# Mixer input projections as products of rounded parts and residues

## The edit

The input projections of both layers (`MIX_SEQ`: 13 slabs a layer, 50 quarters) become split products. The rows are split once a layer: the high part goes into the place of `xn`, the residue overwrites `hT`. Of the four slab slots three hold raw slabs during the mixers, and the fourth holds a ring of four high quarters; the residue of a quarter overwrites its raw values in place. `highs` (ScalarE) and `lows` (VectorE) are called at fixed points of the mixers' code. Three RWKV scratch tiles move, the small `dt` product runs with its loops exchanged, and the merge copies the rows' parts where it computed them before.

```diff
+MIX_SEQ = [("xbc", 0), ("xbc", 1), ("z",), ("rqk", 0), ("rqk", 1), ("rv",), ("rg",), ("lora",), ("rwk",), ("rwr",),
+           ("rwv",), ("gate", 0, 0), ("gate", 0, 1)]
+BY_ROWS = ("z", "rv", "rg", "gate")
+MIX_SLOTS = 3
+
+
+def mix_quarters():
+
+    return [(m, q) for m, key in enumerate(MIX_SEQ) for q in range(2 if key[0] == "lora" else 4)]
+
+
+MIX_Q = mix_quarters()
+NX = len(MIX_Q)
+
+Q_MIX = (0, NX + NM + len(DENSE_SEQ))
+Q_MERGE = (NX, 2 * NX + NM + len(DENSE_SEQ))
+Q_DENSE = NX + NM
...
+        def twice(name, cols):
+
+            with nc.sbuf_tensor(name, [P, cols], F32) as plainly:
+                pass
+            return plainly, sb(name + "_r", cols, F32R)
+
+        xn, xn_r = twice("xn", TT * D)
+        hT, hT_r = twice("hT", KT * T)
+        slab, slab_r = twice("slab", SLOTS * KT * W)
+        xn = xn[:, :].rearrange("p (t d) -> p t d", t=TT)
+        hT = hT[:, :].rearrange("p (k t) -> p k t", k=KT)
+        slab = slab[:, :].rearrange("p (s n) -> p s n", s=SLOTS)
+        slab_r = slab_r[:, :].rearrange("p (s n) -> p s n", s=SLOTS)
+        m_h = xn_r[:, :].rearrange("p (k t) -> p k t", k=KT)
+        m_l = hT_r[:, :].rearrange("p (k t) -> p k t", k=KT)
...
-        w_y = xn[:, 0, 0:512]
-        w_t = xn[:, 0, 512:1024]
-        w_o = xn[:, 1, :].rearrange("p (t n) -> p t n", t=TT)
+        w_y = area(68, 512)
+        w_t = area(56, 512)
+        w_o = yT[:, 0].rearrange("p c t -> p (c t)").rearrange("p (t n) -> p t n", t=TT)
...
-        def use_slab(pe, key):
+        slabs, spent_by, slot_of, fills_of = [], {}, [], []
+
+        def use_slab(key):
+
             n = len(slabs)
             slabs.append(key)
-            pe.wait_ge(sem(f"slab{n % SLOTS}"), 16 * (n // SLOTS + 1))
-            return slab[:, n % SLOTS, :]
+            mixing = key[:1] + key[2:] in MIX_SEQ
+            before = slot_of[-1] if slot_of else -1
+            slot = (before + 1) % (MIX_SLOTS if mixing else SLOTS)
+            slot_of.append(slot)
+            fills_of.append(slot_of.count(slot))
+            return n
+
+        def slab_in(eng, n):
+
+            eng.wait_ge(sem(f"slab{slot_of[n]}"), 16 * fills_of[n])
+
+        def mix_slab(l, m):
+
+            return next(i for i, key in enumerate(slabs) if key == (MIX_SEQ[m][0], l) + MIX_SEQ[m][1:])
+
+        def mix_raw(l, n, where_to):
+
+            m, q = MIX_Q[n - Q_MIX[l]]
+            cols = 256 if MIX_SEQ[m][0] == "lora" else W
+            s = where_to[:, slot_of[mix_slab(l, m)], 0:KT * cols].rearrange("p (k n) -> p k n", k=KT)
+            return s[:, 2 * q:2 * q + 2, :] if MIX_SEQ[m][0] in BY_ROWS else s[:, :, q * P:(q + 1) * P]
+
+        def mix_high(l, n):
+
+            m, _ = MIX_Q[n - Q_MIX[l]]
+            a = slab_r[:, SLOTS - 1, (n % RING) * QUARTER:(n % RING + 1) * QUARTER]
+            return a.rearrange("p (k n) -> p k n", k=2 if MIX_SEQ[m][0] in BY_ROWS else KT)
...
-            def channel_pair(b, w, c0):
-
+            def mixed(l):
+
+                n = Q_MIX[l] + mixed_at[0]
+                mixed_at[0] += 1
+                return n
+
+            def channel_tile(b, l, i):
+
+                n = mixed(l)
+                hi, lo = mix_high(l, n), mix_raw(l, n, slab_r)
+                out = b[:, i * T:(i + 1) * T]
+                if n == Q_MIX[l]:
+                    need(pe, "hx", l, 4)
+                    need(pe, "q_hi", 0, n + 1)
+                    for k in range(KT):
+                        mm(out, hi[:, k, :], m_h[:, k, :], start=k == 0, stop=False)
+                    need(pe, "q_lo", 0, n + 1)
+                    for k in range(KT):
+                        mm(out, lo[:, k, :], m_h[:, k, :], start=False, stop=False)
+                    for k in range(KT):
+                        if k % 2 == 0:
+                            need(pe, "hl", l, k // 2 + 1)
+                        m = mm(out, hi[:, k, :], m_l[:, k, :], start=False, stop=k == KT - 1)
+                else:
+                    need(pe, "q_lo", 0, n + 1)
+                    for k in range(KT):
+                        mm(out, hi[:, k, :], m_h[:, k, :], start=k == 0, stop=False)
+                        mm(out, hi[:, k, :], m_l[:, k, :], start=False, stop=False)
+                        m = mm(out, lo[:, k, :], m_h[:, k, :], start=False, stop=k == KT - 1)
+                up(m, "q_used")
+                return n
+
+            def row_quarter(b, l, n, q, tt):
+
+                need(pe, "q_lo", 0, n + 1)
+                hi, lo = mix_high(l, n), mix_raw(l, n, slab_r)
+                ts = slice(tt * P, (tt + 1) * P)
+                for k in range(2):
+                    kt = 2 * q + k
+                    mm(b[:, :], m_h[:, kt, ts], hi[:, k, :], start=kt == 0, stop=False)
+                    mm(b[:, :], m_l[:, kt, ts], hi[:, k, :], start=False, stop=False)
+                    m = mm(b[:, :], m_h[:, kt, ts], lo[:, k, :], start=False, stop=kt == KT - 1)
+                return m
+
+            def mix_spent(n_slab, n):
+
+                spent_by[n_slab] = ("q_used", n + 1)
+
+            def pair(l, name, sig, k):
+
+                b = open_bank(pe, "G", name, sig, l, k)
                 for i in range(2):
-                    for k in range(KT):
-                        m = mm(b[:, i * T:(i + 1) * T], w[:, k, c0 + i * P:c0 + (i + 1) * P], hT[:, k, :],
-                               start=k == 0, stop=k == KT - 1)
-                return m
-
-            def token_tile(b, w, tt):
-                for k in range(KT):
-                    m = mm(b[:, :], hT[:, k, tt * P:(tt + 1) * P], w[:, k, :], start=k == 0, stop=k == KT - 1)
-                return m
-
-            def view(s, cols=W):
-                return s[:, 0:KT * cols].rearrange("p (k n) -> p k n", k=KT)
+                    n = channel_tile(b, l, i)
+                full_once_used(name, n)
+                return n
 
             def pairs(l, key, jobs):
-                w = view(use_slab(pe, key), 256 if len(jobs) == 1 else W)
-                for n, (name, sig, k) in enumerate(jobs):
-                    b = open_bank(pe, "G", name, sig, l, k)
-                    full(channel_pair(b, w, 2 * P * n), name)
-                spent(len(slabs) - 1, name)
+                n_slab = use_slab(key)
+                for name, sig, k in jobs:
+                    n = pair(l, name, sig, k)
+                mix_spent(n_slab, n)
...
             def tiles(l, key, names, sig, k0):
-                w = view(use_slab(pe, key))
-                for tt in range(TT):
-                    b = open_bank(pe, "G", names[tt], sig, l, k0 + tt + 1)
-                    full(token_tile(b, w, tt), names[tt])
-                spent(len(slabs) - 1, names[-1])
+                n_slab = use_slab(key)
+                bs = [open_bank(pe, "G", names[tt], sig, l, k0 + tt + 1) for tt in range(TT)]
+                for q in range(4):
+                    n = mixed(l)
+                    for tt in range(TT):
+                        m = row_quarter(bs[tt], l, n, q, tt)
+                    up(m, "q_used")
+                for name in names:
+                    full_once_used(name, n)
+                mix_spent(n_slab, n)
...
-                for tt in range(TT):
-                    for k in range(KT):
-                        need(pe, "hT", 2 * l, k // 2 + 1)
+                for k in range(KT):
+                    need(pe, "hT", 2 * l, k // 2 + 1)
+                    for tt in range(TT):
                         m = mm(b[:, 8 * tt:8 * tt + 8], hT[:, k, tt * P:(tt + 1) * P], wdt[:, k, :],
-                               start=k == 0, stop=k == KT - 1)
+                               start=k == 0 and tt == 0, stop=k == KT - 1, skip_group_check=True)
                 full(m, ("dt", l))
...
+                n0, name = Q_MIX[l] + mixed_at[0], ("gate", l, i, half, tt)
+                b = open_bank(pe, "G", name, "gsig", l, 4 * i + 2 * half + tt + 1)
+                for q in range(4):
+                    m = row_quarter(b, l, n0 + q, q, tt)
+                    if tt:
+                        up(m, "q_used")
+                if tt:
+                    full_once_used(name, n0 + 3)
+                    mixed_at[0] += 4
+                    mix_spent(half_used[0], n0 + 3)
+                else:
+                    full(m, name)
...
+                slot = slot_of[n]
+                before = [i for i in range(n) if slot_of[i] == slot]
+                if before:
+                    name, value = spent_by[before[-1]]
                     sp.wait_ge(sem(name), value)
+                if slot == SLOTS - 1 and slabs[n][0] in ("gate", "branch", "out"):
+
+                    sp.wait_ge(sem("q_used"), Q_MERGE[slabs[n][1]])
                 s, k, c = src(key)
-                sp.dma_start(slab[:, n % SLOTS, 0:k * c].rearrange("p (k n) -> p k n", k=k), s)\
-                    .then_inc(sem(f"slab{n % SLOTS}"), 16)
+                sp.dma_start(slab[:, slot, 0:k * c].rearrange("p (k n) -> p k n", k=k), s)\
```

(133 more changed lines are left out.)

5 lines of the change are left out of this document (removed).

## The program it belongs to

```python
for layer in range(DEPTH):                       # DEPTH = 2
    h = rms_norm(x, norm1_w[layer])              # (1, 256, 1024)
    wl = w_in[layer]                             # (1024, IN_COLS)
    p_rw = h @ wl[:, :c1]                        # RWKV-7: 3*512 + 64 + 64 + 128 columns
    p_ssm = h @ wl[:, c1:c2]                     # Mamba-2: 512 + 1024 + 8
    p_ret = h @ wl[:, c2:c3]                     # retention: 4*512
    gate_logits = h @ wl[:, c3:]                 # 3*1024
    y_rw, y_ssm, y_ret = rwkv7_mix(...), mamba2_mix(...), retention_mix(...)
    merged = sum(sigmoid(gate_i) * (y_i @ w_branch[layer, i]))
    x = x + merged @ w_out[layer]
    h2 = rms_norm(x, norm2_w[layer])
    x = x + (swiglu(h2) if layer % 2 == 0 else moe_swiglu(h2))   # dense, then 8 experts, top 2
return rms_norm(x, final_norm_w)
```

## Baseline

| What | Value |
| --- | --- |
| Median of the runs | 2183.64 us |
| Profiled execution | 2192.57 us, span 2190.7 us |
| TensorE matmul, busy | 2062.1 us (94%) |
| VectorE, busy | 1501.9 us (69%) |
| ScalarE, busy | 1145.3 us (52%) |
| Mean granted TensorE clock | 0.968 of full |

### Profiler output for the unedited kernel

One profiled execution on the slowest core, in us unless ns is written; L12 is line 12 of the kernel. 1 busy time (PEld: TensorE's weight loads), 2 busy tenths in 40 slices (PEclk: granted clock), 3 DMA queues, 4 the chain that ended last, 5 costly groups with the idle time before them and its releaser, 6 DMA issues.

```text
span 2190.7 us, 28058 instructions
## 1 busy us (share of the span) xinstructions
PE 2062.1 (94%) x10284; PEld 1700.4 (78%) x10284; DVE 1501.9 (69%) x1765; ACT 1145.3 (52%) x1371; POOL 116.0 (5%) x124
## 2 busy tenths in 40 slices
PE   8899889989999999889978999999999999999997
PEld 7767777779998757677867888788787888878785
DVE  3334545655553433644648999899998999999996
ACT  2112224444441112224427777777777877787785
POOL 0110230000000110221000000000000000000000
PEclk9999899989998999899989999999999999999998
DMA  8243103535553234102346989899998999999893
GB/s 306 78 141 115 39 1 118 190 115 192 174 190 108 95 123 147 39 1 103 128 144 244 373 322 384 305 375 351 347 375 307 374 329 372 350 336 377 323 374 122
DMA packets 212826, 486.79 MB, mean 222 GB/s; under 512 B 10528, under 2 KB 14752, under 8 KB 212544
## 3 DMA queue, kind: packets, MB, share of 16 engines
q1 hardware_dynamic: 207936, 481.37, 60.9%
q10 hardware_dynamic: 4736, 3.40, 0.5%
HBM read 483.69 MB, written 1.05 MB: 221 GB/s over the span
## 4 chain that ended last, share of the span: by engine, by line
PE 82%; DVE 11%; issue 4%; ACT 3%; POOL 1%; DMA 0%; DVEq 0%; ACTq 0%; POOLq 0%
PE bank L514 9%; PE bank L1088 8%; PE bank L1090 8%; PE bank L1089 8%; PE bank L520 4%; PE bank L1081 4%; PE bank L1083 4%; PE bank L1082 4%; PE bank L802 2%; PE bank L930 2%; PE bank L972 2%; PE bank L824 2%; DVE split L2060 2%; PE bank L931 2%; PE bank L932 2%
## 5 line engine op out<-in xcount | busy, mean ns | idle before, releaser
L2060 DVE TENSOR_TENSOR split<-slab,split 128x1024 fp32r<-128x1024 f32 x672 | 799.5, 1221 | 48.4 <-ACT split L1503 28.6
L1503 ACT CAST split<-slab 128x1024 fp32r<-128x1024 f32 x672 | 697.3, 1051 | 153.6 <-PE bank L1090 94.2
L1088 PE MATMUL bank<-split 128*128 128x512 f32 x896 | 356.6, 398 | 13.1 <-DVE split L2060 13.0
L1090 PE MATMUL bank<-split 128*128 128x512 f32 x896 | 350.7, 391 | 0.0
L1089 PE MATMUL bank<-split 128*128 128x512 f32 x896 | 349.6, 390 | 0.0
L1785 DVE TENSOR_TENSOR split<-slab,split 128x1024 fp32r<-128x1024 f32 x138 | 168.1, 1224 | 145.4 <-ACT split L1382 144.7
L1382 ACT CAST split<-slab 128x1024 fp32r<-128x1024 f32 x138 | 143.9, 1049 | 193.7 <-PE bank L932 70.1
L514 PE MATMUL bank<-hT,slab 128*128 128x256 f32 x960 | 217.2, 388 | 0.0
L1088 PEld LDWEIGHTS bank<-split 128*128 128x128 f32 x896 | 168.7, 188 | 51.3 <-DVE split L2060 17.6
L514 PEld LDWEIGHTS bank<-hT,slab 128*128 128x128 f32 x960 | 186.3, 195 | 25.9
L1090 PEld LDWEIGHTS bank<-split 128*128 128x128 f32 x896 | 168.5, 188 | 36.6
(11 more groups left out here) (338 smaller groups left out, 2812.1 us busy)
## 6 DMA issues: line engine op xcount, KB each, us to landing
slab<-in_moe_wg SPq DMA_DIRECT2D x112, 1024.0 KB, 7.3
slab<-in_moe_wu SPq DMA_DIRECT2D x112, 1024.0 KB, 7.5
slab<-in_moe_wd SPq DMA_DIRECT2D x112, 1024.0 KB, 7.1
slab<-in_w_in SPq DMA_DIRECT2D x32, 2048.0 KB, 7.8
slab<-in_w_branch SPq DMA_DIRECT2D x6, 2048.0 KB, 7.9
slab<-in_ffn_wg SPq DMA_DIRECT2D x5, 2048.0 KB, 7.7
slab<-in_ffn_wu SPq DMA_DIRECT2D x5, 2048.0 KB, 7.7
slab<-in_ffn_wd SPq DMA_DIRECT2D x5, 2048.0 KB, 8.7
```

What stands on the lines that cost most here:

```text
L1088: mm(out[:, :], e_xh[:, par, kt, :], hi[:, ws], start=kt == 0, stop=False)
L1090: m = mm(out[:, :], e_xh[:, par, kt, :], lo[:, ws], start=False, stop=kt == KT - 1)
L1503: up(copy(ring(i)[0], e_raw[h % RAW][:, (i % 2) * QUARTER:(i % 2 + 1) * QUARTER]), "m_hi")
L2060: up(TTo(lo, e_raw[h % RAW][:, (i % 2) * QUARTER:(i % 2 + 1) * QUARTER], plain(hi), ALU.subtract), "m_lo")
```

## On the chip

New time over old: 0.9918, so faster.

The changed kernel took 2170.51 us (median of five runs, 2169.57 to 2172.75) against 2183.64 us for the kernel before. The ratio is 0.9918, 95% interval 0.99 to 0.9935: faster, by about 18 us by the ratio and 13 us by the medians. The profiled spans are 2168.6 and 2190.7 us.

What follows compares the result with a forecast made beforehand. The prediction took TensorE to bound the kernel where the change acts, the two mixer stretches. It summed 2183.6 - 68 (shorter input products) + 33 (given back) to about 2149 us, with a range of 2120 to 2174 us.

Steps and rivals of the forecast that it cites:

- the term of the products: Input products of the two mixer stretches on TensorE: replacing float32 products by short ones saves 68 us.
- The forecast's two terms: In the mixer stretches: 68 us saved on input products, and 30 to 35 us given back, entered as 33.
- Short products start 0.12 and 0.227 us apart: Input products on TensorE: 1,440 short ones at 0.12 us and 480 at 0.227 us, together 282 us.
- The product stream shrinks by 68 us: TensorE's input products: from 356.7 to 282 us, about 75 us less at most, taken as 68.
- 100 roundings and residues of 105 and 122 us: Added work for 100 quarter slabs: 1.05 us each on ScalarE, 1.22 us each on VectorE.
- Give back 30 to 35 us for work in the way and later starts: Mixers: helper work at fixed queue places, convolution, triangular-inverse core and later layer starts cost 30 to 35 us.
- Three raw slots suffice, later stages keep their time: Mixer slab transfers keep up with three slots, a slab lasting 11 us; dense and expert stages keep their time.
- The rival at 2235 us: Mixers: all 100 residues land in TensorE waits, 122 us outweighing 68; kernel about 2235 us; chance of slower 0.08.

## Afterwards

### Why the size was wrong while the direction and the range were right

The kernel was forecast at 2149 us, 35 us faster, with a range of 2120 to 2174; it took 2170.51 us, 13 us faster by the medians and 18 by the ratio 0.9918 (0.99 to 0.9935), near the upper end of the range. **The main cause of the gain** is the price of the products: with everything else of the change kept and one float32 product put back for each three short ones, the kernel ran at 1.0152 of the kernel before, so the short products bring 51 us. **The main cause of the miss against the forecast** is the term of the products: TensorE's input products became 54 us shorter, not 68. The forecast's two terms made 35 us of gain and came to 18, and 14 of these 17 us are that term. **What the change loses again**, 35.8 us, is lost by where ScalarE's and VectorE's work now stands. The largest single place is the retention stage: with VectorE's masks put ahead of its gate products, and nothing else altered, the kernel took 2159.52 us, 0.9851 of the kernel before, 14.6 us less than the changed one by the ratios.

- *Short products start 0.12 and 0.227 us apart: right.* They do in the changed kernel, where TensorE runs at its full clock. The Trainium skill, page "FP8 and Floating Point Precision", has true float32 as four passes through the array; the trace agrees as to the price, since a 512-column float32 product took 0.86 us (two records, 0.43 us each), 3.8 times the 0.227 us of a short one.
- *The product stream shrinks by 68 us: wrong by 14.* It went from 353.0 to 298.8 us, counted from start to start with the waits taken out. Some 5 of the 14 us are a reading: the forecast took the float32 products by their busy time, 356.7 us, while their starts at full clock (0.216 and 0.429 us a record) make 344.6 us, so that even at full clock only 63 us could be saved. The other 9 are products below full pace, which the forecast did not count: by their starts 17 us of the short products' time is above full pace, 15.9 of it in 131 products of about half pace, against 8.4 us before. The mean granted clock in the two mixer stretches went from 0.95 and 0.94 to 0.92 and 0.91. The LoRA product behind retention, for one, took 6.9 us in the first layer and 8.1 in the second instead of 5.8.
- *100 roundings and residues of 105 and 122 us: right*, at 103.7 and 121.7. Their total is not what they cost. With the residues made small, so that VectorE did 103 us less in the two stretches, the kernel gained only 16 us; with the roundings small too, nothing more.
- *Give back 30 to 35 us for work in the way and later starts: close in sum, and that by luck, since place and kind were others.* Waits rose by 25.6 us and TensorE's other work, which the forecast did not count, by 10.2. The forecast looked to the convolutions, where TensorE did not come to wait, and to the triangular inverses, where the stage got shorter (126.5 to 121.7 us and 128.8 to 128.5). The waits rose for the Mamba-2 result (0.8 to 4.2 us a layer), for the masks and keys of retention (1.1 to 3.5 us in the first layer, 3.9 in the second), and before the first layer's first core (2.9 to 6.8). That core begins 0.1 us after VectorE's last step for it, before and after the change, so the gate products in front of it, 2.4 us shorter, could bring nothing.
- *What the forecast left out* is that the wait slows the work behind it. In the first layer's retention 2.4 us more waiting became 7 us, mainly because the next 32 matmuls took 6.93 instead of 3.68 us at a granted clock of 0.50. With the masks ahead of the gate products, TensorE's waits fell by 4.0 us and its other work by 10.8. With extra unread products in the wait the 32 matmuls took 3.68 us again in the first layer, though the same chain went on beside them, and 6.93 in the second. The Trainium skill, page "TensorE: Matmul & The Clock Gate", section "What's actually happening", says that the default state is throttled and that activity releases it, with 1.2 and 2.4 GHz as the two levels; this trace agrees, with 0.50 and 1.00. It is not shown that keeping the clock up everywhere would pay: with extra products where TensorE waits longest the ratio stayed at 0.9909 (0.9887 to 0.9931).
- *Three raw slots suffice, later stages keep their time: right.* No wait of TensorE in the mixers is for a DMA, and from the second layer's merge to the end it is 1171.5 us before and 1168.1 after.
- *The rival at 2235 us, every residue in a wait*, did not come: before input products TensorE waited 3.3 us for residues in both layers together. What the residues cost, some 16 us, they cost in VectorE's queue.

The retention chain in numbers: after the last product of the gate slab ScalarE ran a rounding (1.04 us), a table load (1.28) and both sigmoids (1.08), then VectorE the gate products (1.28), the masks and the keys. Before the change the table load and one sigmoid lay under the products. With the four roundings moved behind the sigmoids, and their residues behind the masks, the ratio was 0.986 (0.9822 to 0.9898) and the place took 9.6 us instead of 16.0, so the rounding, not the simultaneous end of the two tiles, is what tips it. On the table load, the Trainium skill, page "ScalarE: Activation LUTs", section "What ACT_TABLE_LOAD costs", gives about 1283 ns and a drain of about 1380 ns for a switch. The trace has the 1.28 us, but the load began 0.03 us after the rounding ended and the sigmoid came 0.01 us after the load; by these rows there is no drain of that size here.

What stays open: the other longer waits (the Mamba-2 result, the core) were not removed one by one, and neither the small residues nor the roundings behind the sigmoids were run together with the masks first, so it is not known how far these gains add up. Slow work is read from starts and granted clocks; how much of the 10.2 us in TensorE's other work is the clock, and how much is groups that follow each other differently, was not isolated.

### What to carry to other kernels

When a product on the bounding engine is made cheaper by preparing operands on its helpers, ask not what the helpers' work adds up to but what stands behind each insertion in their queues: here 103 us less of it on VectorE brought some 16 us and shorter roundings nothing more, while moving a layer's few roundings that waited for a ring place, from in front of a table load to behind the sigmoids, brought some 13 us. Put such a step behind the results that the bounding engine waits for, or take these results first. And price a wait with the slow clock behind it.

### What the runs showed of the hardware that was not expected

- A wait need not be long for the clock to fall. In retention the longest was 2.21 us and the next 1.27, with 4 matmuls between them, and the granted clock was 0.65 and then 0.50 for 8 us. Before the change, with one wait of 1.07 us there, it stayed at 1.00. Like waits need not do the same: in the kernel with extra products in the waits, waits of 0.15 and 1.74 us left the 32 matmuls of the first layer at 3.68 us, and waits of 0.15 and 1.73 us in the second were followed by 6.93 us.
- The profile's granted clock can miss slow work. In the changed kernel's first layer the products between 26.7 and 28.5 us started 0.21 us apart, then 0.12, while the windows there show 1.00. With the masks first, products started 0.21 us apart at 26.2 to 26.8 us too, and the window from 24 to 28 us shows 0.63. So the mean clock of the changed kernel's first stretch is, if anything, a little below the 0.92 that the view gives.
